# Low parts of the heads' weights: four GpSimd operations of 256 columns per chunk in place of one of 1024

**Profile.** The page is one execution under the profiler, slowest core; times in us unless marked ns, Lnnn a source line. Parts: engine busy times, 40 slices in busy tenths (PEclk is TensorE's granted clock), DMA queues, the critical chain, the costliest instruction groups (busy, mean ns, idle before and its releaser), DMA issues.

```text
span 1368.9 us, 17440 instructions
## 1 busy us (share of the span) xinstructions
PE 1352.0 (99%) x6477; PEld 1133.9 (83%) x6477; DVE 849.2 (62%) x1450; ACT 574.7 (42%) x1008; POOL 456.1 (33%) x288
## 2 busy tenths in 40 slices
PE   8999999999999999999999999999999999999998
PEld 6888888888888888888888888888888887888886
DVE  7988766473744445453588468746865665434586
ACT  7663353344444344325453545444454534111122
POOL 0197555454544555430022102200220021222551
PEclk9999999999999999999999999999999999999999
DMA  8422333322333334381327131721272065453543
GB/s 331 161 101 95 112 120 123 121 96 94 121 123 133 130 125 152 120 234 49 94 63 200 51 105 48 231 79 46 88 206 63 17 240 207 127 189 139 173 139 108
DMA packets 64334, 176.32 MB, mean 129 GB/s; under 512 B 21905, under 2 KB 22033, under 8 KB 62198
## 3 DMA queue, kind: packets, MB, share of 16 engines
q1 hardware_dynamic: 59962, 162.44, 35.5%
q10 hardware_dynamic: 3168, 8.70, 2.0%
q0 software_dynamic: 1120, 4.06, 1.0%
HBM read 130.39 MB, written 44.79 MB: 128 GB/s over the span
## 4 chain that ended last, share of the span: by engine, by line
PE 90%; DVE 3%; POOL 3%; ACT 2%; DMA 1%; issue 1%; SPq 0%; DVEq 0%; ACTq 0%; POOLq 0%
PE banks L590 25%; PE banks L592 25%; PE banks L591 25%; PE banks L1381 2%; PE banks L1391 2%; POOL wlo L714 2%; PE banks L1341 2%; PE banks L1347 2%; PE banks L1330 1%; PE banks L1339 1%; PE banks L1400 1%; PE banks L554 1%; PE banks L1369 1%; PE banks L582 1%; PE banks L1357 1%; DMA raw_lo<-in_x 1%
## 5 line engine op out<-in xcount | busy, mean ns | idle before, releaser
L590 PE MATMUL banks<-h_hi,whi 128*128 128x512 f32 x584 | 235.5, 403 | 1.1 <-ACT szb L1449 0.8
L1239 POOL TENSOR_TENSOR wlo<-wraw,whi 128x1024 fp32r<-128x1024 f32 x32 | 82.1, 2566 | 456.3 <-ACT whi L1465 431.2
L592 PE MATMUL banks<-h_hi,wlo 128*128 128x512 f32 x584 | 228.0, 390 | 0.0
L591 PE MATMUL banks<-h_lo,whi 128*128 128x512 f32 x584 | 227.5, 389 | 0.0
L714 POOL TENSOR_TENSOR wlo<-w_sum,whi 128x512 fp32r<-128x512 f32 x104 | 152.0, 1464 | 129.2 <-ACT whi L839 129.2
L590 PE MATMUL banks<-t_hi,whi 128*128 128x512 f32 x416 | 161.9, 389 | 0.0
L591 PE MATMUL banks<-t_lo,whi 128*128 128x512 f32 x416 | 161.8, 389 | 0.0
L592 PE MATMUL banks<-t_hi,wlo 128*128 128x512 f32 x416 | 161.8, 389 | 0.0
L985 DVE TENSOR_TENSOR c_sum<-c_sum,banks 128x512 f32<-128x512 f32 x182 | 124.8, 686 | 40.6 <-PE banks L592 27.8
L839 ACT ACTIVATE whi<-w_sum 128x512 fp32r<-128x512 f32 x104 | 65.4, 630 | 155.7 <-PE banks L592 93.5
L592 PEld LDWEIGHTS banks<-h_hi,wlo 128*128 128x128 f32 x584 | 109.6, 188 | 23.6
(11 more groups left out here) (369 smaller groups left out, 2688.7 us busy)
## 6 DMA issues: line engine op xcount, KB each, us to landing
wraw<-in_w_all SPq DMA_DIRECT2D x74, 512.0 KB, 4.4
raw<-in_w_all SPq DMA_DIRECT2D x26, 512.0 KB, 4.3
queries_keys<-fin SPq DMA_DIRECT2D x12, 1024.0 KB, 4.0
qa<-queries_keys SPq DMA_DIRECT2D x12, 768.0 KB, 12.5
s_wada<-in_w_ada_cols SPq DMA_DIRECT2D x16, 512.0 KB, 6.4
attn_values<-fin SPq DMA_DIRECT2D x6, 1024.0 KB, 4.0
tn<-attn_values SPq DMA_DIRECT2D x12, 512.0 KB, 9.2
sig_c<-merge_gates SPq DMA_DIRECT2D x6, 1024.0 KB, 6.6
```

Of the source, the lines that this page charges most:

```text
L590: t_.matmul(out, w_hi, x_hi, start=first, stop=False)
L591: t_.matmul(out, w_hi, x_lo, start=False, stop=False)
L592: return t_.matmul(out, w_lo, x_hi, start=False, stop=last)
L1239: nc.gpsimd.tensor_tensor(to, wraw[:, q % 2, :], hi.bitcast(F32), ALU.subtract).then_inc(w_split, 1)
```

**Old kernel.**

| | value |
|---|---|
| time, median of 3 runs | 1370.34 us (1368.57 to 1370.37) |
| the profiled execution: its own time / its span | 1370.72 us / 1368.9 us |
| granted TensorE clock | 0.998 |
| PE (matmul) busy | 1352.0 us, 99% |
| VectorE (DVE) busy | 849.2 us, 62% |
| ScalarE (ACT) busy | 574.7 us, 42% |
| GpSimd (POOL) busy | 456.1 us, 33%, 288 instructions |
| the operation of the change, 32 chunks of `wlo` | 82.1 us busy, 2566 ns mean |

**Computes.**

```python
h = rms_norm(x, g_norm[l]) * (1.0 + scale) + shift
proj = h @ w_in[l]                      # (1024 x 1024) @ (1024 x 11272)
xa, va, oa, za, ia, fa, qa, ka, vat, zb, ga, gb = jnp.split(proj, split_at, axis=-1)
xc = jax.nn.silu(causal_depthwise_conv(xa, w_conv[l], b_conv[l]))
q_m = jnp.einsum('bshd,hde->bshe', xc_h, w_q_mlstm[l])
k_m = jnp.einsum('bshd,hde->bshe', xc_h, w_k_mlstm[l]) * (MLSTM_HEAD_DIM ** -0.5)
h_m = mlstm_chunkwise(q_m, k_m, v_m, ia + b_igate[l], fa + b_fgate[l])
...
x = x + gate * (merged @ w_out[l])
return rms_norm(x, g_final)
```

**Modification.** The one subtraction over 1024 columns becomes four over 256 columns each, in the same order, with the semaphore `w_split` raised by the last. It concerns the 32 chunks of the heads and the four after them; the low parts of the other stages stay as they are.

```diff
-    PARTS_OF = 4
+    PARTS_OF, QUARTERS = 4, 4
...
             pool.wait_ge(w_high, q - 2)
-            nc.gpsimd.tensor_tensor(to, wraw[:, q % 2, :], hi.bitcast(F32), ALU.subtract).then_inc(w_split, 1)
+            for e in range(QUARTERS):
+                part = slice(e * D // QUARTERS, (e + 1) * D // QUARTERS)
+                low = nc.gpsimd.tensor_tensor(to[:, part], wraw[:, q % 2, part], hi[:, part].bitcast(F32), ALU.subtract)
+            low.then_inc(w_split, 1)
```

**Effect.** Slower: a run takes 1.0% more time than it did.

The changed kernel takes 1383.11 us (median of 4, 1382.22 to 1385.24) against 1369.45 us: ratio 1.010, 95% interval 1.0088 to 1.0112. It is 13.7 us slower; 1370.3 us was forecast. The profiled execution took 1385.24 us, with a span of 1383.1 us beside the 1368.9 of before.

The account below looks back on a forecast made before the run. The prediction took TensorE to bound the heads' stretch; some 20 us more on GpSimd over 36 chunks would mostly fit in slack, adding 0 to 0.5 us. Forecast 1370.3 us, range 1368.5 to 1372.0: no measurable change.

Parts of the forecast that it names:

- TensorE bounds this stretch: Stretch of the four heads: TensorE busy 571.9 of 575.0 us at full granted clock, recorded waits 2.5 us, none on GpSimd.
- a slower low part costs only what passes its slack: Stretch of the four heads: GpSimd works about a sixth of the time, so a slower low part costs only beyond slack.
- the price without company: Each chunk's low part on GpSimd: 0.74 us per quarter, 2.96 us for four, 0.56 us more than one operation.
- the price beside VectorE: Low parts while VectorE reads: single operation already up to 3.37 us; four could each be held up, 1 us more allowed.
- the entrance (1.7 us): First chunk: low part ends at 576.21 us, TensorE first reads it at 577.92; 0.6 to 1 us more still fits.
- the last chunk (1.06 us): Low part ends at 1123.73 us, next product begins at 1124.79; 0.6 to 1 us more fits or leaks some tenths.
- elsewhere a low part is a chunk ahead: All chunks but the entrance and the last: the low part is made a whole chunk before TensorE needs it.
- Its strongest way there: Entrance, last chunks, heads' short gaps: quarters interleave badly with VectorE, low parts take 6 us, TensorE stands, 1376 us; slower 0.06.

**Why the prediction was wrong.**

**The main cause.** Cutting the low part of a chunk of weights (`wlo`, one subtraction on GpSimd) into four operations made GpSimd wait for VectorE four times instead of once, and in five chunks that was more than TensorE's slack. The very last low part went from 3.05 to 8.89 us; TensorE stood 4.7 us for it and then ran at half clock for 5.2 us, 7.5 us in all. In each of the four heads one low part made TensorE wait 1.2 to 1.5 us; by the fourth, the work behind it started 6.4 us later than before. With 0.3 us more on the way to the last chunk that is the 14.2 us by which the profiled spans differ (1383.1 and 1368.9). With those five low parts whole again and the other 31 still in quarters the kernel took 1370.33 us, ratio 1.0004 (0.9994 to 1.0014) to the kernel before. With the last one alone in quarters it took 1376.47 us, 6.6 us more than the 1369.90 us of the kernel before. With VectorE held back until the last low part was done, the four quarters took 2.82 us, TensorE didn't stand there, and the time fell from 1383.11 to 1378.60 us.

**Right: TensorE bounds this stretch, and a slower low part costs only what passes its slack.** TensorE was busy 571.9 of 575.0 us there. Where a low part was not yet needed its length cost nothing: with 31 chunks in quarters and the critical five whole, one of the 31 took 9.60 us and TensorE waited for none.

**Right: the price without company.** From 2398 ns for 1024 columns and 1292 ns for 512 the estimate was 0.74 us a quarter and 2.96 us for four; the median quarter took 740 ns, and four in a row that meet no VectorE take 2.82 us.

**Wrong: the price beside VectorE.** The prediction saw that the single operation went up to 3.37 us there, and allowed 1 us more for four. That took the surplus of one operation, 1 us, as a surplus of the chunk. It put GpSimd's extra time at some 20 us in all; it was 62.7. The surplus belongs to each operation: quarters took 1.7 us beside VectorE's convolution and 1.75 to 2.51 us beside its scaling of 1024 columns, so a chunk took 4.8, 6.2, 8.9 or 9.6 us, by how many of its quarters met VectorE. At the last chunk the low part took 3.05 us in one operation, 4.33 in two and 8.89 in four. The case for it was in the profile before. VectorE's operation beside the last low part took 4.07 us there and 2.02 in head 1, which says that the two engines hold each other off for whole operations. And early in the same trace short operations of GpSimd already stood in a row beside VectorE:

```profile
78.52 2.27 POOL L714 TENSOR_TENSOR wlo<-w_sum,whi 128x512 fp32r<-128x512 f32 x1
80.75 2.28 POOL L714 TENSOR_TENSOR wlo<-wraw,whi 128x512 fp32r<-128x512 f32 x1
...
L921 DVE TENSOR_TENSOR t_lo<-t_lo_raw,t_hi x8: 1209/2308/2319, 65.3 to 86.3; 128x1024 fp32r<-128x1024 f32 x8
```

Each of GpSimd's operations takes 2.27 us there against a median of 1.29, and most of VectorE's 2.31 us against 1.21 at the least. So each operation has a surplus of 1 us of its own; four of 256 columns would come to 4 x (0.74 + 0.98) = 6.9 us by it, an estimate that is far past the last chunk's slack. The Trainium skill's page "SBUF — State Buffer", section "SBUF: two separate sides", states the same lock: of a GpSimd operation that reads SBUF and a VectorE operation with two SBUF inputs, the one that starts first has the shared ports for its whole length and the other is blocked. By that rule each of four operations can be blocked anew, and the trace agrees with 1.75 to 2.49 us for each of the last four against 0.74 free.

**Wrong: only two places were looked at for slack.** The prediction took the entrance (1.7 us) and the last chunk (1.06 us), and said that elsewhere a low part is a chunk ahead. In every head one is not, as ScalarE makes its high part late (in head 1 it waits 2.25 us for the raw weights to land). In head 0 the third projection chunk's low part ended at 598.24 us and TensorE began on it at 599.68, 1.4 us later; in head 1 the fourth's was wanted 0.4 us after its end. In head 2 there was no slack at all: TensorE's weight load (PEld) already waited 0.24 us for it. The profile before shows the low part and its first use in heads 1 and 2, and the last row is TensorE in head 1 after the change:

```profile
737.45 2.40 POOL L1239 TENSOR_TENSOR wlo<-wraw,whi 128x1024 fp32r<-128x1024 f32 x1 [12.06 <-ACT whi L1465]
740.21 0.39 PE L590 MATMUL banks<-whi,h_hi 128*128 128x512 f32 x1
...
867.26 2.40 POOL L1239 TENSOR_TENSOR wlo<-wraw,whi 128x1024 fp32r<-128x1024 f32 x1 [12.34 <-ACT whi L1465]
869.71 0.19 PEld L590 LDWEIGHTS banks<-whi,h_hi 128*128 128x128 f32 x1 [0.24 <-POOL wlo L1239]
...
743.41 0.50 PE L590 MATMUL banks<-whi,h_hi 128*128 128x512 f32 x1 [1.50 <-POOL wlo L1241]
```

In quarters the low part of head 0 went from 2.55 to 5.38 us and that of head 1 from 2.40 to 4.8 us. The entrance, the first chunk, had no VectorE operation in its way and did fit: its four quarters took 2.82 us and TensorE doesn't wait there.

**Wrong: what a stand costs.** The prediction gave a slower outcome a chance of 0.06. Its strongest way there, low parts of 6 us beside VectorE and 1376 us, named the right mechanism and was 7 us short of the 1383.11 measured. It had TensorE standing, but no term for its clock. Behind the 4.68 us idle the granted clock was 0.50 (1.2 GHz), and 13 intervals between matmuls took 5.57 us in place of 2.95: 2.6 us more. Behind idles of 1.2 to 1.5 us in the heads the next matmuls were 0.23 us apart as before, but for the first pair (0.34). The Trainium skill's page "TensorE: Matmul & The Clock Gate", Part 1, has an idle array go to 1.2 GHz and a busy one back to 2.4; the trace agrees at the last chunk.

**Not settled.** That GpSimd and VectorE take turns is read from durations and from the run without VectorE beside the last low part. Which kinds of VectorE operation block, and by how much each, wasn't tried one by one. Nor was VectorE held back in the heads; that those four waits have the same cause is read from the same lengthening of the quarters there. The profiled execution of the changed kernel is the longest of its four, so the 14.2 us split up here is that execution's, beside 13.7 us by the medians.

**What to carry to other kernels.**

Before cutting a GpSimd operation into pieces, look at what VectorE does beside it: if an operation of either engine is there sometimes twice its usual length, they may hold each other off, and each piece may pay a wait of its own. Count the surplus of one operation once for each piece, and compare the sum with the slack at every place where the operation stands, not only at those that look tight. And a stand of TensorE can cost more than itself: here 2.6 us of lower clock on top of 4.8 us, and 1.7 us on top of 4.1 where the last chunk alone was in quarters.

**What the runs showed that I had not expected.**

- The same quarter of 256 columns takes 0.74 us free and up to 2.51 us beside VectorE; over the run GpSimd's busy time rises by 62.7 us, of which four free operations in place of one explain 36 x (2.82 - 2.40) = 15 us.
- VectorE gains from it: it is busy 10.3 us less. By the reading of turns it now stands for a quarter and not for a whole low part (4.07 us before and 2.48 us after for the same operation beside the last low part).
- Of the other 31 chunks the fold parts took up to 6.2 us and the fifth projection chunks of heads 1 to 3 up to 9.6 us, longer than the last low part, with no wait of TensorE: the loss hung on 5 of 36 places.
